# Norms ahead of the output projection, sums in PSUM, GpSimd without arithmetic, some weight units as whole fp32 products

## The chip, the cores and the metric

The kernel runs on the eight cores of one Trainium2 chip. Each core computes 128 of the 1024 tokens to the end, and the keys and values of all 1024 tokens for itself; the cores don't exchange anything. The time is that of the slowest core, in device microseconds. Each core has TensorE (PE in the profile), VectorE (DVE), ScalarE (ACT), GpSimd (POOL) and SyncE (SP), and each engine works through its own instructions in order.

## What is computed

One layer, in fp32, cut to what matters here:

```python
z = rmsnorm(h, mix_pre_norm) @ w_in                    # q, k, v, forget logits, g
att = fox_attention(q, k, v, log_f)                    # 8 heads, causal, bias c[t] - c[s]
gm = chunked_spatial_gating(g, gm_w_s, gm_b_s, gm_v_norm)
mixed = concatenate([rmsnorm(att, g_att), rmsnorm(gm, g_gm)])
h = h + rmsnorm(mixed @ w_out, mix_post_norm)
a, b = split(rmsnorm(h, ffn_pre_norm) @ w_ffn_in)
h = h + rmsnorm((silu(a) * b) @ w_ffn_out, ffn_post_norm)
e = rmsnorm(p @ w_ple, ple_norm)
h = h + sigmoid(rmsnorm(h) @ w_ple_gate) * e
```

## The kernel before

All weights come as 104 **units** of 128 x 1024 fp32, 512 KB each, in the order of use: keys 0 to 3, values 4 to 7, gv 8 to 11, queries 12 to 15, gu 16 to 19, the output projection 20 to 27 (first the gm rows, 20 to 23, then the attention rows, 24 to 27), ple 28 and 29, the FFN 30 to 95 in eleven chunks, and the gate 96 to 103. SyncE loads them in this order into raw slots (`raw`, L312): a ring of four, six places inside `xs` once each, and from unit 28 on twelve more (`raw_late`), which come free as attention lets go of its keys (`scores_done`) and values (`pv_done`). A load into a used slot waits until the unit in it is split (`split_made`), and everything behind it in SyncE's queue waits too.

A product with fp32 precision is made of three fp32r matmuls. ScalarE rounds a unit into its **high part** (L793), VectorE subtracts to get its **low part** (L1087), both in one of four `w_split` slots, and TensorE multiplies high by high, low by high and high by low (L423 to L425), six matmuls of 512 columns a unit. The activations are split in the same way. `high_units(u)` and `low_units(u)` in an engine's code are the places where it makes all parts up to unit u. For five units (`POOL_LOWS`) GpSimd makes the low part (L401).

**Attention** runs head by head: TensorE computes scores two heads ahead, VectorE adds the bias row and takes the maximum (L1226), ScalarE exponentiates (L902), TensorE turns the probabilities (L606), ScalarE and VectorE each move half of them (L909, L1235), TensorE multiplies by the values (L615). The bias rows are 512 KB broadcasts that GpSimd issues (L332) into five buffers; heads 5 to 7 reuse the first three. Between the heads stand the gm group's steps and the parts of units 20 to 23.

**The output projection** takes unnormed rows: gm is multiplied by its gain (L1257), turned and multiplied into banks 7 and 0; attention likewise (L1274) into banks 2 and 3. The norms' factors come behind it: ScalarE scales the gm sums on their way out of PSUM (L938), VectorE scales the attention sums and adds (L1290). For the next norm, `y_both` is y times both gains (L1293), where `gain_both` and `x_gained` are products that GpSimd makes (L389, L390); its quarters, with x added (L1307), are turned (L674), split and multiplied by the first FFN units, while GpSimd makes `y_post` (L408) and VectorE the h of the residual stream (L1320). The factor of the FFN's own norm is applied to the results of the chunks (L993, L1337).

**The gate** follows the FFN in the same manner: y_gm in quarters, turned, split, multiplied by units 96 to 103.

Names in the code that follows: `unit_used` counts units that TensorE has finished, `split_made` and `high_made` parts made, `AT[...]` is a unit's place in the stream of loads, `LAST_IN_X` that of unit 20.

## Time and profile before

| | us |
|---|---|
| median of 3 runs | 309.33 (309.08 to 310.62) |
| the profiled execution | 309.42 |
| its span, core 0, the slowest | 307.2 |
| spans of the eight cores | 299.3 to 307.2 |
| busy: TensorE, VectorE, ScalarE, GpSimd | 283.9, 221.1, 201.1, 38.8 |
| moved by DMA | 67.89 MB, mean 221 GB/s |

The span runs from the first to the last instruction of a core. A row of the timeline has the start, the duration, the engine, the line of the kernel, what it writes and reads, how many there are, and in brackets how long the engine was idle before it and what released it. Matmuls overlap: a row's duration is longer than the distance to the next. fp32 matmuls (not fp32r) leave two records each.

### The profile page before, as it was taken

The page shows a single profiled execution, that of the slowest core. Times are in us where ns is not written, and L with a number is a line of the kernel's source. Part 1 is how long each engine was busy: PE and PEld are TensorE (multiplying, and loading weights), DVE is VectorE, ACT ScalarE, POOL GpSimd, SP SyncE. Part 2 cuts the span into 40 slices and gives each one's busy share as a digit, 9 for nine tenths or more (in the row PEclk, how much of TensorE's full clock was granted, in tenths as well). Part 3 has the DMA queues.
Part 4 walks back from the last instruction along what each step waited for, and adds up shares of the span by engine and source line. Part 5 has one row for each costly group of instructions (what it writes and reads, how often), then busy time and mean ns, then how long its engine had stood idle before and what let it go on. Part 6 is the DMA issues. An engine that isn't in the chain of part 4 may idle for free.

```text
span 307.2 us, 3854 instructions; the slowest of 8 cores (299.3 to 307.2 us)
## 1 busy us (share of the span) xinstructions
PE 283.9 (92%) x1427; PEld 231.0 (75%) x1427; DVE 221.1 (72%) x248; ACT 201.1 (65%) x265; POOL 38.8 (13%) x46
## 2 busy tenths in 40 slices
PE   6899999999999999999399947889999999999994
PEld 5577788888888888889299735568887888888674
DVE  0889519937530059884575798889998999998885
ACT  2968316644512589965273943798889888888892
POOL 3120200000040000004044093300000000000042
PEclk9799999999999999999779995999999999999999
DMA  6999400042159996106967999999999999999201
GB/s 156 325 307 340 152 2 0 1 138 87 52 147 231 287 284 235 70 0 106 264 247 243 291 301 349 330 354 343 332 314 327 337 356 336 326 316 367 119 1 68
DMA packets 24514, 67.89 MB, mean 221 GB/s; under 512 B 2232, under 2 KB 8376, under 8 KB 24496
## 3 DMA queue, kind: packets, MB, share of 16 engines
q1 hardware_dynamic: 21936, 59.29, 59.1%
q0 software_dynamic: 2272, 7.83, 9.2%
q10 hardware_dynamic: 288, 0.52, 0.7%
q8 instruction: 11, 0.18, 0.2%
q14 instruction: 7, 0.06, 0.1%
HBM read 67.08 MB, written 0.56 MB: 220 GB/s over the span
## 4 chain that ended last, share of the span: by engine, by line
PE 76%; DVE 9%; DMA 5%; ACT 4%; issue 3%; POOL 1%; DVEq 0%; ACTq 0%
PE ps L423 22%; PE ps L425 21%; PE ps L424 21%; DMA bias<-c_scratch 3%; PE ps L615 2%; DMA head<-x_head 2%; ACT w_split L793 2%; DVE y_both L1307 2%; DVE w_split L1087 2%; PE ps L606 1%; DVE y_both L1293 1%; PE ps L475 1%; PE ps L473 1%; DVE h L1320 1%; POOL w_split L401 1%
## 5 line engine op out<-in xcount | busy, mean ns | idle before, releaser
L1087 DVE TENSOR_TENSOR w_split<-raw_late,w_split 128x1024 fp32r<-128x1024 f32 x55 | 65.6, 1221 | 5.4 <-ACT w_split L793 3.2
L1087 DVE TENSOR_TENSOR w_split<-raw,w_split 128x1024 fp32r<-128x1024 f32 x37 | 46.9, 1279 | 30.7 <-ACT w_split L793 30.2
L793 ACT ACTIVATE w_split<-raw_late 128x1024 fp32r<-128x1024 f32 x60 | 62.3, 1058 | 4.1 <-PE ps L425 4.1
L793 ACT ACTIVATE w_split<-raw 128x1024 fp32r<-128x1024 f32 x37 | 38.9, 1058 | 24.0 <-PE ps L425 22.1
L423 PE MATMUL ps<-w_split,h_t 128*128 128x512 f32 (+1 forms) x112 | 44.5, 398 | 1.9 <-POOL w_split L401 1.2
L425 PE MATMUL ps<-w_split,h_t 128*128 128x512 f32 (+1 forms) x112 | 42.6, 381 | 0.0
L424 PE MATMUL ps<-w_split,h_t 128*128 128x512 f32 (+1 forms) x112 | 42.5, 379 | 0.0
L423 PE MATMUL ps<-w_split,xs 128*128 128x512 f32 x88 | 34.4, 390 | 0.0
L425 PE MATMUL ps<-w_split,xs 128*128 128x512 f32 x88 | 34.3, 389 | 0.0
L424 PE MATMUL ps<-w_split,xs 128*128 128x512 f32 x88 | 34.2, 389 | 0.0
L401 POOL TENSOR_TENSOR w_split<-raw_late,w_split 128x1024 fp32r<-128x1024 f32 x5 | 13.3, 2661 | 114.8 <-ACT w_split L793 114.8
L423 PEld LDWEIGHTS ps<-w_split,h_t 128*128 128x128 f32 x112 | 21.4, 191 | 7.9 <-issue 1.7
L423 PE MATMUL ps<-xs,w_split 128*128 128x512 f32 x62 | 25.0, 403 | 0.0
L424 PE MATMUL ps<-xs,w_split 128*128 128x512 f32 x62 | 24.7, 398 | 0.0
L425 PE MATMUL ps<-xs,w_split 128*128 128x512 f32 x62 | 24.6, 397 | 0.0
L425 PEld LDWEIGHTS ps<-w_split,h_t 128*128 128x128 f32 x112 | 21.4, 191 | 4.2
L424 PEld LDWEIGHTS ps<-w_split,h_t 128*128 128x128 f32 x112 | 21.4, 191 | 3.2
L425 PEld LDWEIGHTS ps<-w_split,xs 128*128 128x128 f32 x88 | 16.5, 188 | 3.5
L423 PEld LDWEIGHTS ps<-w_split,xs 128*128 128x128 f32 x88 | 16.5, 188 | 3.4
L424 PEld LDWEIGHTS ps<-w_split,xs 128*128 128x128 f32 x88 | 16.5, 188 | 3.3
L902 ACT ACTIVATE probs<-probs,neg_max 128x1024 f32<-128x1024 f32 x8 | 9.2, 1151 | 12.9 <-DVE neg_max L1226 12.9
L423 PE MATMUL ps<-w_split,hid_t 128*128 128x512 f32 x44 | 17.3, 394 | 0.0
(212 smaller groups left out, 506.9 us busy)
## 6 DMA issues: line engine op xcount, KB each, us to landing
raw_late<-weights SPq DMA_DIRECT2D x60, 512.0 KB, 12.5
raw<-weights SPq DMA_DIRECT2D x37, 512.0 KB, 11.1
bias<-c_scratch POOLq DMA_DIRECT2D x8, 512.0 KB, 13.1
raw_late<-x_t SPq DMA_DIRECT2D x7, 512.0 KB, 13.0
raw_x<-weights SPq DMA_DIRECT2D x6, 512.0 KB, 14.1
raw<-weights ACTq DMA_DIRECT2D x2, 256.0 KB, 6.8
ws<-ws_t POOLq DMA_DIRECT2D x1, 512.0 KB, 8.3
x_own<-x SPq DMA_DIRECT2D x1, 512.0 KB, 6.8
```

Source lines behind the costliest of these rows:

```text
L401: pool.tensor_tensor(w[:, 1, :], raw[RAW[AT["w", u]][0]], w[:, 0, :].bitcast(fp32), ALU.subtract).then_inc(pool_split, 1)
L423: nc.tensor.matmul(bank, a_high, b_high, start=first, stop=False)
L424: nc.tensor.matmul(bank, a_low, b_high, start=False, stop=False)
L425: return nc.tensor.matmul(bank, a_high, b_low, start=False, stop=last)
L473: nc.tensor.matmul(rows[0:LOW_AT + HEADS], wf_split[:, k, :], xs[:, tok, 0, k, :], start=k == 0, stop=False, skip_group_check=True)
L475: mm = nc.tensor.matmul(rows[0:HEADS], wf_split[:, k, 0:HEADS], xs[:, tok, 1, k, :], start=False, stop=k == KT - 1, skip_group_check=True)
L606: mm = nc.tensor.transpose(ps[:, 4 + half, kb % 4 * P:(kb % 4 + 1) * P], probs[hd % 3][:, kb * P:(kb + 1) * P], ident[:, :])
L615: mm = nc.tensor.matmul(ps[:, 6, ch], probs_t[hd % 2][:, kb, :], values_sb[:, kb, ch], start=kb == 0, stop=kb == CHUNKS - 1)
L793: ins = act.activation(as_slot(slot, w_split[n % SPLIT_SLOTS][:, 0, :]), raw[slot], ACT.Copy)
L902: act.activation(probs[hd % 3][:, :], probs[hd % 3][:, :], ACT.Exp, scale=-1.0, bias=neg_max[:, hd:hd + 1], accum_out=row_sum[:, hd:hd + 1 ...
L1087: ins = dve.tensor_tensor(as_slot(slot, w[:, 1, :]), raw[slot], as_slot(slot, w[:, 0, :].bitcast(fp32)), ALU.subtract)
L1307: dve.scalar_tensor_tensor(out=dst[:, quarter], in0=rows[:, quarter], scalar=scale[:, 0:1], in1=residual[:, quarter], op0=ALU.mult, op1=AL ...
```

## The change

The norms of gm and of attention are applied to the rows ahead of the projection: mean square, root and reciprocal of each come before the turn, and gain and factor are multiplied in at once. Both groups then add up in the same PSUM banks (7 and 0), unit by unit, and the gm units run after the last head, none within head 7. ScalarE no longer copies gm sums out (L938), VectorE no longer adds (L1290). The squares of y are taken from PSUM; y_both reads PSUM and the post gain alone; the row add gives h itself, and the FFN's gain is applied per column of the turned rows, where they are split.

GpSimd makes no products and no low parts of units in this stretch; two small products at the very end and the setup stay. Its load of gain_mix moves behind the bias rows, and gain_ffn isn't loaded. Units 28, 29, 30 and 96 (`WHOLE`) aren't split: TensorE multiplies them as fp32, two matmuls of 512 columns for six. For this the first 256 columns of the turned rows are kept whole in `h_first`, and their split follows later. Units 31, 34 and 99 now get their low parts from VectorE. Three more raw slots (`raw_more`) hold units 21 to 23 first. The warm-up matmuls ahead of the gate are 20 instead of 32. Factors 1/n move into the squares.

Cut to what the prediction speaks of:

```diff
-POOL_LOWS = (U_PLE + 1, U_FFN, U_FFN + 1, U_FFN + 4, U_GATE + 3)
-WARM_UP, KEEP_WARM = 45, 32
+WHOLE = (U_PLE, U_PLE + 1, U_FFN, U_GATE)
+WARM_UP, KEEP_WARM = 45, 20
...
+MORE_SLOT = VALUE_SLOT + VALUE_SLOTS
+SLOTS = MORE_SLOT + 3
...
-            free.extendleft(reversed(range(KEY_SLOT, SLOTS)))
+            free.extendleft(reversed(range(KEY_SLOT, MORE_SLOT)))
+        if i == max(once) + 1:
+            free.extendleft(reversed(range(MORE_SLOT, SLOTS)))
...
+                elif before is not None and STREAM[before][1] in WHOLE:
+                    sp.wait_ge(unit_used, STREAM[before][1] + 1)
                 elif before is not None:
                     sp.wait_ge(split_made, before + 1)
+                elif slot > MORE_SLOT:
+                    sp.wait_ge(split_made, LAST_IN_X + 1)
+                elif slot == MORE_SLOT:
+                    sp.wait_ge(unit_used, U_GU + 4)
...
-                    pool.wait_ge(split_made, LAST_IN_X + 1)
-                    row(gain_mix, gains[G_MIX:G_MIX + 1, :], gain_mix_in)
                 if hd >= len(bias):
                     pool.wait_ge(scored, hd - len(bias) + 1)
                 row(bias[hd % len(bias)], c_scratch[hd:hd + 1, :], bias_in[hd % len(bias)])
+            pool.wait_ge(split_made, LAST_IN_X + 1)
+            row(gain_mix, gains[G_MIX:G_MIX + 1, :], gain_mix_in)
...
-            row(gain_ffn, gains[G_FFN:G_FFN + 1, :], gain_ffn_in)
             pool.wait_ge(unit_used, U_GU + 4)
             row(gain_ffn_post, gains[G_FFN_POST:G_FFN_POST + 1, :], gain_ffn_post_in)
-            pool.wait_ge(gain_post_in, 16)
-            pool.wait_ge(gain_ffn_in, 16)
-            pool.wait_ge(x_own_in, 16)
-            pool.tensor_tensor(gain_both[:, :], gain_post[:, :], gain_ffn[:, :], ALU.mult).then_inc(products_made, 1)
-            pool.tensor_tensor(x_gained[:, :], x_own[:, :], gain_ffn[:, :], ALU.mult).then_inc(products_made, 1)
-            pool.wait_ge(p_high_made, 1)
-            pool.tensor_tensor(p_split[:, 1, :, :], p_raw[:, :, :], p_split[:, 0, :, :].bitcast(fp32), ALU.subtract
-                               ).then_inc(p_ready, 1)
             pool.wait_ge(p_turned, 2 * HEADS)
             row(gain_ple, gains[G_PLE:G_PLE + 1, :], gain_ple_in)
-            def low_part(u):
-                pool.wait_ge(high_made, AT["w", u] + 1)
-                w = w_split[u % SPLIT_SLOTS]
-                pool.tensor_tensor(w[:, 1, :], raw[RAW[AT["w", u]][0]], w[:, 0, :].bitcast(fp32), ALU.subtract
-                                   ).then_inc(pool_split, 1)
-            for u in POOL_LOWS[:3]:
-                low_part(u)
...
-            pool.wait_ge(pv_done, HEADS)
-            pool.wait_ge(y_made, 2)
-            pool.tensor_tensor(y_post[:, :], y[:, :], gain_post[:, :], ALU.mult).then_inc(y_post_ready, 1)
-            for u in POOL_LOWS[3:]:
-                low_part(u)
...
+            def mixed_out(u, n, c, rows_of):
+                w = unit_ready(u)
+                for half in range(2):
+                    k = 2 * n + half
+                    mm = half_unit(Y_BANKS[c], rows_of(k), w, half, u < U_OUT_ATT and k == 0, u >= U_OUT_ATT and k == 3)
+                mm.then_inc(unit_used, 1)
...
-                w = unit_ready(U_PLE + k)
+                w = whole_unit(U_PLE + k)
                 for c in range(2):
-                    mm = half_unit(4 + c, (p_split[:, 0, k, :], p_split[:, 1, k, :]), w, c, k == 0, k == 1)
+                    mm = nc.tensor.matmul(ps[:, 4 + c, :], p_raw[:, k, :], w[:, c * BANK:(c + 1) * BANK],
+                                          start=k == 0, stop=k == 1)
...
+            def rows_first(src, u, bank, banks, ready, turned, first_made, split):
+                turn_quarter(src, 0, banks[0], ready, turned)
+                turn_quarter(src, 1, banks[1], ready, turned)
+                for k in range(2):
+                    pe.wait_ge(first_made, k + 1)
+                    mm = nc.tensor.matmul(ps[:, bank, :], h_first[:, k, :], whole_unit(u)[:, k * BANK:(k + 1) * BANK],
+                                          start=k == 0, stop=False)
+                    turn_quarter(src, 2 + k, banks[2 + k], ready, turned)
+                mm.then_inc(unit_used, 1)
+                for n in range(1, 4):
+                    w = unit_ready(u + n)
+                    for half in range(2):
+                        k = 2 * n + half
+                        pe.wait_ge(split, k - 1)
+                        mm = half_unit(bank, rows_t(k), w, half, False, k == KT - 1)
+                    mm.then_inc(unit_used, 1)
...
+                if n == 5:
+                    root("gm", gm_squared, gm_rooted)
...
+                if n == 6:
+                    dve.wait_ge(gm_rooted, 1)
+                    inverse("gm")
                     dve.wait_ge(gain_mix_in, 16)
-                    dve.tensor_tensor(gv[:, :], gm[:, :], gain_mix[:, D_ATT:D_MODEL], ALU.mult).then_inc(gm_ready, 1)
+                    dve.scalar_tensor_tensor(out=gv[:, :], in0=gm[:, :], scalar=stat["gm"][2][:, 0:1],
+                                             in1=gain_mix[:, D_ATT:D_MODEL], op0=ALU.mult, op1=ALU.mult).then_inc(gm_ready, 1)
...
-            def gm_out(c):
-                act.wait_ge(unit_used, U_OUT_GM + 2 * c + 2)
-                if c == 0:
-                    act.wait_ge(gm_rstd_ready, 1)
-                act.activation(y_gm[:, c * BANK:(c + 1) * BANK], ps[:, (7, 0)[c], :], ACT.Copy, scale=stat["gm"][2][:, 0:1]
-                               ).then_inc(gm_out_done, 1)
...
-                dve.scalar_tensor_tensor(out=y[:, half], in0=ps[:, 2 + c, :], scalar=stat["att"][2][:, 0:1], in1=y_gm[:, half],
-                                         op0=ALU.mult, op1=ALU.add).then_inc(y_made, 1)
-                dve.wait_ge(y_made, c + 1)
-                step(dve.tensor_tensor(y_both[:, half], y[:, half], gain_both[:, half], ALU.mult))
+                dve.wait_ge(y_squared, c + 1)
+                step(dve.tensor_tensor(y_both[:, half], ps[:, Y_BANKS[c], :], gain_post[:, half], ALU.mult))
```

On GpSimd, from the load of p to the end of the loads; before, the bias rows stand behind gain_mix:

```order
L374 DMA p_raw<-p_t 128x256
L332 DMA gain_mix<-gains 128x1024
L332 DMA bias_91<-c_scratch 128x1024
L332 DMA bias_92<-c_scratch 128x1024
L332 DMA bias_93<-c_scratch 128x1024
L332 DMA gain_post<-gains 128x1024
L332 DMA gain_ffn<-gains 128x1024
L332 DMA gain_ffn_post<-gains 128x1024
L389 TENSOR_TENSOR gain_both<-gain_post,gain_ffn 128x1024
L390 TENSOR_TENSOR x_gained<-x_own,gain_ffn 128x1024
L392 TENSOR_TENSOR p_split<-p_raw,p_split 128x256
```

After:

```order
L403 DMA p_raw<-p_t 128x256
L361 DMA bias_94<-c_scratch 128x1024
L361 DMA bias_95<-c_scratch 128x1024
L361 DMA bias_96<-c_scratch 128x1024
L361 DMA gain_mix<-gains 128x1024
L361 DMA gain_post<-gains 128x1024
L361 DMA gain_ffn_post<-gains 128x1024
L361 DMA gain_ple<-gains 128x1024
```

The three bias rows have moved ahead of gain_mix, gain_ffn is gone, and so are the three products.

On VectorE, from the first y to the end of the rows' split; `raw_late` rows are low parts of units. Before:

```order
L1087 TENSOR_TENSOR w_split_49<-raw_late_57,w_split_49 128x1024
L1290 SCALAR_TENSOR_TENSOR y<-ps,stats,y_gm 128x512
L1293 TENSOR_TENSOR y_both<-y,gain_both 128x512
L1290 SCALAR_TENSOR_TENSOR y<-ps,stats,y_gm 128x512
L1293 TENSOR_TENSOR y_both<-y,gain_both 128x512
L1101 RECIPROCAL stats<-stats 128x1
L1307 SCALAR_TENSOR_TENSOR y_both<-y_both,stats,x_gained 128x256 x3
L1302 TENSOR_TENSOR h_t<-ps,h_t 128x256
L1307 SCALAR_TENSOR_TENSOR y_both<-y_both,stats,x_gained 128x256
L1302 TENSOR_TENSOR h_t<-ps,h_t 128x256 x2
L1087 TENSOR_TENSOR w_split_49<-raw_late_61,w_split_49 128x1024
L1302 TENSOR_TENSOR h_t<-ps,h_t 128x256
```

After:

```order
L1098 TENSOR_TENSOR w_split_49<-raw_late_60,w_split_49 128x1024
L1297 TENSOR_TENSOR y_both<-ps,gain_post 128x512
L1098 TENSOR_TENSOR w_split_50<-raw_late_61,w_split_50 128x1024
L1297 TENSOR_TENSOR y_both<-ps,gain_post 128x512
L1112 RECIPROCAL stats<-stats 128x1
L1305 SCALAR_TENSOR_TENSOR h<-y_both,stats,x_own 128x256 x4
L1098 TENSOR_TENSOR w_split_51<-raw_late_62,w_split_51 128x1024
L1320 SCALAR_TENSOR_TENSOR h_t<-ps,head,h_t 128x128 x6
L1098 TENSOR_TENSOR w_split_52<-raw_late_63,w_split_52 128x1024
L1311 TENSOR_TENSOR h_t<-h_first,h_t 128x256
```

The two reads of y are gone, the four row adds stand together and write h, the low parts of two more units stand between, and the split of the first block of h_t comes last.

On TensorE, at the entry of the FFN (L423 to L425 are the three matmuls of a split product). Before, with the last matmul of ple ahead:

```order
L425 MATMUL ps<-w_split_50,p_split 128x512
L674 MATMUL ps<-ident,y_both 128x128 x6
L423 MATMUL ps<-w_split_51,h_t 128x512
L424 MATMUL ps<-w_split_51,h_t 128x512
L425 MATMUL ps<-w_split_51,h_t 128x512
L423 MATMUL ps<-w_split_51,h_t 128x512
L424 MATMUL ps<-w_split_51,h_t 128x512
L425 MATMUL ps<-w_split_51,h_t 128x512
L674 MATMUL ps<-ident,y_both 128x128 x2
L423 MATMUL ps<-w_split_52,h_t 128x512
L424 MATMUL ps<-w_split_52,h_t 128x512
```

After, with the last matmul of the attention rows ahead:

```order
L429 MATMUL ps<-w_split_52,att_t 128x512
L681 MATMUL ps<-raw_late_57,p_raw 128x512 x2
L681 MATMUL ps<-raw_late_58,p_raw 128x512 x2
L688 MATMUL ps<-ident,h 128x128 x4
L702 MATMUL ps<-raw_late_59,h_first 128x512
L688 MATMUL ps<-ident,h 128x128 x2
L702 MATMUL ps<-raw_late_59,h_first 128x512
L688 MATMUL ps<-ident,h 128x128 x2
L427 MATMUL ps<-w_split_49,h_t 128x512
L428 MATMUL ps<-w_split_49,h_t 128x512
```

The ple and first FFN units are multiplied whole, and the last two turns stand between the two whole products of unit 30.

## Rows read from the trace of the kernel before

**Rows 1.** the cores: span from first to last instruction, mean granted TensorE clock

```profile
core 0: 307.2 us, clock 0.972
...
core 5: 305.9 us, clock 0.982
```

**Rows 2.** stages: busy us (count) of PE, PEld, DVE, ACT, POOL; PEclk, DMA share, GB/s

```profile
138.00:150.00 12.00, 8.93 (x73) 8.08 (x72) 4.12 (x6) 4.84 (x9) 3.64 (x7) 1.00 0.74 159
150.00:160.00 10.00, 7.75 (x47) 7.07 (x48) 8.10 (x12) 6.81 (x12) 1.81 (x1) 0.66 0.81 283
...
176.00:188.00 12.00, 5.84 (x27) 4.26 (x25) 11.83 (x11) 4.90 (x11) 10.01 (x4) 0.83 0.98 318
...
206.00:285.00 79.00, 79.00 (x357) 64.61 (x357) 73.41 (x77) 66.15 (x79) 0.00 (x0) 1.00 1.00 336
```

**Rows 3.** timeline of GpSimd, the loads in attention

```profile
138.16 0.53 POOL L332 DMA_DIRECT2D gain_mix<-gains  x1 [28.28 <-DVE w_split L1087]
138.68 1.57 POOL L332 DMA_DIRECT2D bias<-c_scratch  x3
```

**Rows 4.** timeline of VectorE, unit 20's low part and the score of head 5

```profile
136.64 1.22 DVE L1087 TENSOR_TENSOR w_split<-raw_x,w_split 128x1024 fp32r<-128x1024 f32 x1
...
149.22 1.22 DVE L1226 CUSTOM_DVE_ANT_0 probs<-ps,bias 128x1024 f32<-128x1024 f32 x1 [7.88 <-DMA bias<-c_scratch]
```

**Rows 5.** timeline of TensorE around the hole in attention

```profile
143.10 1.05 PE L606 MATMUL ps<-ident,probs 128*128 128x128 f32 x8
...
145.04 1.89 PE L615 MATMUL ps<-values_sb,probs_t 128*128 128x64 f32 x16
152.25 1.11 PE L621 MATMUL ps<-ident,gv 128*128 128x128 f32 x4 [5.32 <-DVE gv L1257]
...
156.78 1.89 PE L615 MATMUL ps<-values_sb,probs_t 128*128 128x64 f32 x16
```

**Rows 6.** timeline of VectorE, the norm behind the projection, then that behind the FFN

```profile
176.08 0.74 DVE L1290 SCALAR_TENSOR_TENSOR y<-ps,stats,y_gm 128x512 f32<-128x512 f32 x1
176.86 2.18 DVE L1293 TENSOR_TENSOR y_both<-y,gain_both 128x512 f32<-128x512 f32 x1
...
182.05 5.44 DVE L1307 SCALAR_TENSOR_TENSOR y_both<-y_both,stats,x_gained 128x256 f32<-128x256 f32 x3
...
286.58 1.42 DVE L1370 TENSOR_TENSOR y_both<-ps,gain_ffn_post 128x512 f32<-128x512 f32 x2 [1.03 <-ACT junk L1018]
...
288.23 1.28 DVE L1307 SCALAR_TENSOR_TENSOR y_gm<-y_both,stats,h 128x256 f32<-128x256 f32 x3
```

**Rows 7.** timeline of TensorE: projection's last product, unit 36, warm-up behind the FFN

```profile
177.22 0.39 PE L425 MATMUL ps<-w_split,att_t 128*128 128x512 f32 x1
...
201.46 0.48 PE L423 MATMUL ps<-w_split,h_t 128*128 128x512 f32 x1
...
286.24 1.96 PE L458 MATMUL ps<-ident_bf 128*128 128x128 bf16 x32
```

**Rows 8.** the tile raw, its loads over the whole span

```profile
DMA to landing us min/median/max: 3.0/10.2/21.6
```

**Rows 9.** chain of waits, start and us: eight fp32 matmuls of 128 columns

```profile
43.30 1.78 PE ps L492 x16
```

**Rows 10.** timeline at the gate: first turns, unit 99's low part, its first product

```profile
288.77 1.23 PE L674 MATMUL ps<-ident,y_gm 128*128 128x128 f32 x6 [0.57 <-DVE y_gm L1307]
...
292.40 3.27 POOL L401 TENSOR_TENSOR w_split<-raw_late,w_split 128x1024 fp32r<-128x1024 f32 x1 [96.39 <-ACT w_split L793]
...
295.81 0.47 PE L423 MATMUL ps<-w_split,h_t 128*128 128x512 f32 x1 [0.64 <-POOL w_split L401]
```

**Rows 11.** timeline of VectorE, the first score: of core 0, then of core 5

```profile
127.50 1.22 DVE L1226 CUSTOM_DVE_ANT_0 probs<-ps,bias 128x1024 f32<-128x1024 f32 x1
...
128.85 1.23 DVE L1226 CUSTOM_DVE_ANT_0 probs<-ps,bias 128x1024 f32<-128x1024 f32 x1
```

**Rows 12.** timeline of SyncE, the first loads into raw_late

```profile
162.03 7.19 SPq L312 DMA_DIRECT2D raw_late<-weights  x12
```

More of the change, by code:

```diff
@@ L1022, in _ @@
[L1022 to L1028 removed]
+                if c == 0:
+                    act.wait_ge(y2_squared, 1)
+                    step(act.activation(stat["y2"][0], y_part[:, 0:1], ACT.Identity, bias=eps[:, 0:1]))
```

345 lines of the change are left out of this document (165 added, 180 removed).

## The prediction

> **What bounds the kernel now.** I read the cores first, then the stages, then the engines around each stretch in which TensorE isn't full. Core 0 is the slowest at 307.2 us; core 5 has 305.9 [rows 1]. By stages, TensorE is full to 138 us and again from 206 to 285. Between them it misses 3.1 of 12 us, then 2.3 of 10 at a granted clock of 0.66, then 6.2 of 12 (176 to 188) [rows 2]. So what can be won lies between 138 and 206 and after 285. From 206 to 285 the DMA is full too, at 336 GB/s [rows 2]: TensorE and the transfers are close to each other, and what is won ahead of 206 holds only if the weights keep up.
>
> The first hole is attention. GpSimd issues its DMAs in order. The load of gain_mix waits until VectorE has made the low part of unit 20 (136.64 to 137.8 [rows 4]) and goes out at 138.16; the bias rows of heads 5 to 7 stand behind it, from 138.68 [rows 3]. VectorE sits idle for 7.88 us until the first is there, at 149.22 [rows 4]. TensorE runs out of work at 145.04 + 1.73 = 146.8, starts again at 152.25, and at half clock: the turn of gv, the turn of a head and a head's scores take 156.78 - 152.25 = 4.5 us, where a turn and scores at full clock took 145.04 - 143.10 = 1.9, and the gv turn has half as many transposes as a head's, so 0.4 more [rows 5].
>
> The second hole is the norm behind the output projection. GpSimd computes there, and VectorE's instructions that read two SBUF tiles stretch: y_both takes 2.18 us where the like one after the FFN takes 0.71 (1.42 for two), and three quarters of the row add take 5.44 where they take 1.28. An instruction with one operand in PSUM stays at 0.74 [rows 6]. The last product of the projection starts at 177.22, and unit 36, from which the FFN runs steadily, at 201.46 [rows 7].
>
> **Attention.** The bias rows now stand ahead of gain_mix and wait only for scores 0, 1 and 2: they go out near 129, 130 and 134. Such a row needed 149.2 - 138.7 = 10.5 us with another ahead of it and more behind; they are wanted at 141, 145 and 149, so 12 us or more are there. Removed: 5.5 us of stall (146.8 to 152.25) and 2.1 of half clock (4.5 - 2.4), together 7.6. The first out unit, which filled a gap at head 7, moves behind the loop: the sum of work stays. Added: ScalarE makes the gm root, with a table load, 1.6 us, ahead of move_first(6), which head 7's turn waits for. By my count of ScalarE's queue (score 7 near 150.3, exp to 151.7, root to 153.3, copy to 153.9) TensorE waits about 1.0. After the loop the att chain (mean square, root, reciprocal, product) now lies in front of the turn of att_gained, about 3.2 us, under three out units of 1.4 each: hidden; what is late next is att_split, for VectorE first makes units 24 and 25: 0.4 more than before. Sum: -7.6 + 1.4 = **-6.2**.
>
> Units 21 to 23 are now loaded into new slots, 22 and 23 only when unit 20 is split (137.8). ScalarE wants 22 at about 142. Loads into such slots landed in 3.0 us at the fastest, 10.2 in the median and 21.6 at the longest [rows 8]. The DMA is nearly idle then, so I take about 5, near the fast end, though gain_mix competes. ScalarE has about 3 us of room until exp(5) is wanted: nothing at 5, 3 us lost at the median, and 0 to 3 for the range. gain_mix itself is wanted near 152.
>
> **Norm and FFN entry.** Before: from the projection's end, 177.22 + 0.23, to unit 36 at 201.46: 24.0 us [rows 7]. After, along TensorE: the two ple units as whole fp32 products, four matmuls of 512 columns. Their price isn't in the trace. The nearest rows are 8 fp32 matmuls of 128 columns in 1.78 us, 0.22 each [rows 9]; four times the columns, 0.89. The lower end is two passes at the pitch of the split products: a unit takes (286.24 - 201.46) / 60 = 1.41 us [rows 7], so a product 0.235, and two 0.47. I take 0.9, since 0.22 for 128 columns is what column time would give. That is 3.6 us for ple (2.8 before). Under it lies the y norm: squares from PSUM, y_both at 0.7, root, four row adds at 0.43; the first quarter is there 0.7 + 0.7 + 0.3 + 0.2 + 0.4 = 2.3 us after the projection ends. Then two turns and the copy of the first block 0.5, the whole unit 30 with two turns 1.8 + 0.5, units 31 to 33 4.2, a wait of 0.1, units 34 and 35 2.8, the hidden turn 0.2. Sum 3.6 + 0.5 + 2.3 + 4.2 + 0.1 + 2.8 + 0.2 = 13.7, so **-10.3**. The wait for silu (the h norm from about 7 us after the projection, root, two high parts, a table load of 1.3) ends within a few tenths of the hidden turn; if h is late this is the first to show. With fp32 at 0.47 the sum is 1.5 better at most; with 1.3 a matmul 2.4 worse.
>
> The Trainium skill, "FP8 and Floating Point Precision", TensorE Precision Notes, says that true FP32 takes four passes through the array. By that rule a whole unit is eight passes against six products, and the four whole units would cost TensorE 4 x 2 x 0.235 = 1.9 us more, against which stand 4 high and 4 low parts saved; by the lower end they would gain 1.9. The row of 0.22 for 128 columns is on the side of the rule.
>
> **The gate.** TensorE waits until 295.81 for the low part of unit 99 that GpSimd makes in 3.27 us from 292.40 [rows 10]. VectorE makes it now, by about 291. The turns start at 288.77 [rows 10]; a copy of 128 columns later, at 289.5, the whole unit 96 can start. With two turns it takes 1.8 + 0.4, units 97 and 98 take 2.8, and unit 99 starts at 294.5 where it was 295.81: **-1.3**. Tail unchanged; GpSimd's two small products stay there.
>
> **The sum.** -6.2 - 10.3 - 1.3 = -17.8 on core 0: 289.4. But core 5 began its first score at 128.85, core 0 at 127.50 [rows 1, 11]; core 0 was last only because its bias rows came later than core 5's. That difference is gone with the wait, so core 5 ends last: +1.35, 290.8. For handoffs not counted +0.6: 291.4. The profiled execution took 309.42 at a span of 307.2, so 2.2 lie around it: **293.6**. Its time and the median of the three runs, 309.33, are the same within 0.1.
>
> **Rival 1, weights bind the FFN.** Late units are loaded one after the other from 162.03 on [rows 12] in before, and from about 138 in after, since the extra slots free the queue. 512 KB at 336 GB/s are 1.56 us, a unit's products 1.41. Unit 95, the last of the FFN, is the 74th from unit 22, and four gain rows come between: 78 x 1.56 = 122 us, to 260. Unit 36 starts at 177.45 - 6.2 + 13.7 = 184.95, so unit 95 would be used at 184.95 + 59 x 1.41 = 268.1, and wants to be there 2.5 earlier for its two parts, 265.6. So 5 us are left, and it binds from 1.64 a transfer (320 GB/s). At 1.70 it ends 5 later: 298.6. For it speaks that rows of before came slowly (159 GB/s in 138 to 150 with the bias rows [rows 2]); against it 336 over 79 us. It would give 295 to 299. The Trainium skill, "SBUF — State Buffer", Summary: rules for kernel authors, reckons with about 358 GB/s from HBM; by that, an estimate, a transfer takes 1.46 us and 12 us are left instead of 5, which would all but rule this rival out. The row of 336 is lower.
>
> **Rival 2, a short drop of the clock.** Fewer warm-up matmuls ahead of the gate (20 for 32) leave TensorE idle about 1.3 us instead of 0.6. In attention an idle time of 5.5 us brought half clock. Four us at half clock cost 2: 295.6.
>
> **Rival 3, slower than before.** ScalarE's high part of unit 22 stands ahead of exp(5), and its load starts only at 137.8. If it lands late, attention stops with everything behind it. Wanted at 142 with 3 us of room; each us later counts one, plus 2 of half clock. The 15.9 us of gain forecast are gone when it lands 14 us beyond that, near 159.5: 21.7 us for the load, about the longest seen, 21.6, which fell into a full DMA [rows 8]. It would give 310 to 313.
>
> **Rival 4, the change does little.** If attention were bound by something behind the bias rows, only the norm and the gate would gain: 309.4 - 11.6 = 298 to 300 with the handoffs. In 138 to 150 VectorE is busy for 4.1 us and ScalarE for 4.8 [rows 2], so I see nothing of that kind.
>
> **Chances.** Forecast 0.62 (291 to 295.5), rival 1 0.18, rival 2 0.08, rival 4 0.07, rival 3 0.03, faster than 291 0.02. The range from 290.5 to 299 leaves out about 0.11. A measurement of this kernel can tell about 0.5%, 1.5 us: faster 0.96, within 0.01, slower 0.03.
>
> **What would show it.** Right: no idle of VectorE before bias rows; TensorE's clock near 1.0 from 138 to 190; y_both near 0.7; unit 36 near 185 on core 0; FFN of 84 us; cores within 2 us. Rival 1: ScalarE waiting for raw_late in the FFN, most behind 230. The whole products show their price directly: 0.9 or 0.47. Wrong in attention: an idle time of ScalarE ahead of w_split<-raw_more, or of VectorE ahead of gv<-gm,stats,gain_mix.

## The result and the profile after

| | before | after |
|---|---|---|
| median, us | 309.34 (309.08 to 310.62), 4 runs | 301.05 (299.32 to 303.70), 4 runs |
| ratio, 95% interval | | 0.9729 (0.9660 to 0.9798) |
| profiled execution, us | 309.42 | 301.87 |
| its slowest core, span | core 0, 307.2 | core 1, 300.1 |
| busy on it: TensorE, VectorE, ScalarE, GpSimd | 283.9, 221.1, 201.1, 38.8 | 282.4, 208.9, 196.4, 15.2 |
| DMA | 67.89 MB, 221 GB/s | 67.37 MB, 224 GB/s |

The changed kernel is faster by 8.3 us, where 15.7 were forecast, and it misses the forecast range by 2 us. Executions in which a die ran at a lower clock, and one that lay over 1.5% above the fastest of its kernel, are left out of all medians and ratios here. The cores of the profiled execution:

```profile
core 0: 294.0 us, clock 0.986
core 1: 300.1 us, clock 0.976
core 2: 296.5 us, clock 0.988
...
core 5: 299.5 us, clock 0.982
```

They are 6 us apart, though no core waits for another. To see where, I cut each core's timeline at six starts: the first score, the projection's last product, the first turn of a hidden chunk (L719; in before L691), the warm-up matmuls behind the FFN, the first turn of y_gm, the gate's sigmoid. The five stretches are the differences of these starts:

| us | attention | norm, entry | FFN | to the turns | gate |
|---|---|---|---|---|---|
| before, core 0 | 49.7 | 24.1 | 85.0 | 2.5 | 11.8 |
| before, all cores | 43.8 to 49.7 | 23.6 to 24.1 | 84.9 to 85.0 | 2.5 | 11.8 |
| forecast | 43.5 | 13.7 | 85.0 | 2.5 | 10.5 |
| after, core 1 | 46.8 | 13.8 | 85.7 | 6.3 | 13.2 |
| after, all cores | 42.6 to 46.8 | 13.8 | 85.7 to 88.9 | 5.6 to 6.3 | 12.2 to 13.4 |

The forecast span is core 5's 291.4. Against it core 1 began its first score 1.2 earlier (127.64 for 128.85), lost 3.3 in attention, 0.1 in the norm, 0.7 in the FFN and 6.5 from its end to the sigmoid, and did not need the 0.6 for handoffs: 8.8, and the span is 8.7 longer.

**The norm came as forecast.** TensorE on core 1, answering to [rows 7]:

```profile
174.41 0.39 PE L429 MATMUL ps<-w_split,att_t 128*128 128x512 f32 x1
174.64 3.59 PE L681 MATMUL ps<-raw_late,p_raw 128*128 128x512 f32 x8
178.07 0.60 PE L688 MATMUL ps<-ident,h 128*128 128x128 f32 x4
178.91 1.13 PE L702 MATMUL ps<-raw_late,h_first 128*128 128x512 f32 x2 [0.24 <-ACT h_first L982]
```

Eight records are four fp32 matmuls of 512 columns: 3.59 / 4 = 0.90 each, as taken from the 0.22 for 128 columns. VectorE on core 1, answering to [rows 6]:

```profile
175.56 0.69 DVE L1297 TENSOR_TENSOR y_both<-ps,gain_post 128x512 f32<-128x512 f32 x1
176.29 0.16 DVE L1112 RECIPROCAL stats<-stats 128x1 f32<-128x1 f32 x1
176.49 1.67 DVE L1305 SCALAR_TENSOR_TENSOR h<-y_both,stats,x_own 128x256 f32<-128x256 f32 x4
```

y_both takes 0.69 for 2.18, and four quarters of the row add 1.67, where three took 5.44.

**In attention a load came late.** ScalarE, then TensorE, on core 1:

```profile
141.54 0.57 ACT L932 ACTIVATE probs_t<-ps 128x512 f32<-128x512 f32 x1
146.71 1.06 ACT L812 ACTIVATE w_split<-raw_more 128x1024 fp32r<-128x1024 f32 x1 [4.60 <-DMA raw_more<-weights]
147.67 1.13 ACT L925 ACTIVATE probs<-probs,neg_max 128x1024 f32<-128x1024 f32 x1
```

```profile
145.18 1.89 PE L622 MATMUL ps<-values_sb,probs_t 128*128 128x64 f32 x16
149.52 1.94 PE L613 MATMUL ps<-ident,probs 128*128 128x128 f32 x8 [2.45 <-ACT probs_t L932]
151.11 0.77 PE L597 MATMUL ps<-keys,q_high 128*128 128x512 f32 x1
```

Unit 22, wanted at 142.1, is there at 146.7. That is the sign the prediction named for "wrong in attention". TensorE stalls for 2.45 us, and the turn then takes 1.94 where it took 1.05 in [rows 5]. Core 5 stalled for 1.16 us and took 44.3; the other six had no such stall and took 42.6 to 42.7.

**The weights bind.** Stages of core 1, with the columns of [rows 2]:

```profile
138.00:150.00 12.00, 9.55 (x78) 8.72 (x77) 6.91 (x11) 6.58 (x13) 1.57 (x3) 0.97 0.85 255
150.00:160.00 10.00, 9.42 (x70) 8.65 (x69) 6.13 (x10) 6.57 (x10) 0.53 (x1) 0.87 1.02 296
160.00:206.00 46.00, 45.66 (x210) 35.10 (x210) 38.01 (x50) 35.62 (x55) 0.00 (x0) 1.00 1.00 340
206.00:269.20 63.20, 62.90 (x283) 51.28 (x281) 57.26 (x60) 51.89 (x62) 0.00 (x0) 1.00 1.01 329
138.00:269.20 131.20, 127.53 (x636) 103.75 (x634) 108.31 (x129) 100.65 (x139) 2.09 (x4) 0.99 0.99 323
```

The DMA is full from 150 on, and moves 323 GB/s over the whole stretch. ScalarE's waits for weights in the FFN lie behind 230, as rival 1 said: 3.0 us on this core and 10.9 us on core 2. Two lines of the page say the same: the chain that ended last goes through DMA for 18% of the span (5% before), and a weight load now takes about 18 us to land, so by my estimate some eleven are under way at a time (18 / 1.62).

```profile
PE 70%; DMA 18%; ACT 5%; DVE 4%; issue 2%; SPq 0%; DVEq 0%; ACTq 0%
...
raw_late<-weights SPq DMA_DIRECT2D x48, 512.0 KB, 18.8
raw<-weights SPq DMA_DIRECT2D x34, 512.0 KB, 17.8
```

**The gate's entry.** ScalarE on core 1 at the end of the FFN, whose last product starts at 273.71:

```profile
269.24 1.06 ACT L812 ACTIVATE w_split<-raw_late 128x1024 fp32r<-128x1024 f32 x1 [0.49 <-DMA raw_late<-weights]
270.20 0.36 ACT L1014 ACTIVATE hid_t<-ps 128x256 fp32r<-128x256 f32 x1
272.42 1.06 ACT L812 ACTIVATE w_split<-raw_more 128x1024 fp32r<-128x1024 f32 x1 [1.84 <-DMA raw_more<-weights]
274.41 1.06 ACT L812 ACTIVATE w_split<-raw_more 128x1024 fp32r<-128x1024 f32 x1 [0.94 <-DMA raw_more<-weights]
275.49 1.28 ACT L828 ACT_TABLE_LOAD   x1
276.78 0.29 ACT L828 ACTIVATE stats<-stats,eps 128x1 f32<-128x1 f32 x1
276.98 0.58 ACT L1032 ACTIVATE junk<-ps 128x512 bf16<-128x512 f32 x1
```

The row at 269.24 is unit 95, the last of the FFN, and it waited for its load. Behind it stand the high parts of 97 and 98 (96 is multiplied whole), each waiting for its own load, and only then the root of e with its table load and the squares of y2 (L1032), which the norm ahead of the turns needs. In before only the high part of 96 stood ahead of that root, and it did not wait (core 0, whose FFN ended at 286.24):

```profile
282.61 1.05 ACT L793 ACTIVATE w_split<-raw_late 128x1024 fp32r<-128x1024 f32 x1
283.68 1.28 ACT L806 ACT_TABLE_LOAD   x1
...
285.76 0.60 ACT L1018 ACTIVATE junk<-ps 128x512 bf16<-128x512 f32 x1 [0.48 <-PE ps L425]
```

TensorE on core 1, answering to [rows 10]:

```profile
273.94 1.29 PE L465 MATMUL ps<-ident_bf 128*128 128x128 bf16 x20
280.26 1.12 PE L688 MATMUL ps<-ident,y_gm 128*128 128x128 f32 x4 [5.03 <-DVE y_gm L1305]
281.31 2.08 PE L702 MATMUL ps<-raw_late,h_first 128*128 128x512 f32 x2
283.18 0.63 PE L688 MATMUL ps<-ident,y_gm 128*128 128x128 f32 x2
283.61 1.92 PE L702 MATMUL ps<-raw_late,h_first 128*128 128x512 f32 x2
```

It is idle for 5.03 us, and the whole products, 1.13 at full clock (at 178.91), take 2.08 and 1.92. The granted clock is at its lower level there, 1.2 instead of 2.4 GHz:

```profile
280.26:285.60 5.34, 5.34 (x12) 2.62 (x13) 3.03 (x6) 1.21 (x4) 0.00 (x0) 0.50 0.00 0
```

### The profile page after: what moved, and what is told of

Read it like the earlier page. It is cut to its first block, busy times and chain, and to the rows that moved or that the text cites. A ratio compares the mean times of both kernels' runs of the same rounds, so it can differ in the third digit from the quotient of the medians.

```text
span 300.1 us, 3808 instructions; the slowest of 8 cores (294.0 to 300.1 us)
## 1 busy us (share of the span) xinstructions
PE 282.4 (94%) x1407; PEld 228.4 (76%) x1407; DVE 208.9 (70%) x249; ACT 196.4 (65%) x265; POOL 15.2 (5%) x36
## 2 busy tenths in 40 slices
DMA packets 24370, 67.37 MB, mean 224 GB/s; under 512 B 2216, under 2 KB 8360, under 8 KB 24352
## 4 chain that ended last, share of the span: by engine, by line
PE 70%; DMA 18%; ACT 5%; DVE 4%; issue 2%; SPq 0%; DVEq 0%; ACTq 0%
PE ps L427 19%; PE ps L428 19%; PE ps L429 18%; DMA raw_more<-weights 9%; DMA raw<-weights 6%; DMA head<-x_head 2%; PE ps L702 2%; DVE w_split L1098 2%; PE ps L613 1%; PE ps L482 1%; PE ps L480 1%; PE ps L622 1%; PE ps L681 1%; ACT w_split L812 1%; PE ps L523 1%
## 5 line engine op out<-in xcount | busy, mean ns | idle before, releaser
L1098 DVE TENSOR_TENSOR w_split<-raw,w_split 128x1024 fp32r<-128x1024 f32 x34 | 40.7, 1220 | 26.8 <-ACT w_split L812 26.6
L1098 DVE TENSOR_TENSOR w_split<-raw_late,w_split 128x1024 fp32r<-128x1024 f32 x44 | 53.0, 1223 | 5.6 <-ACT w_split L812 4.7
L812 ACT ACTIVATE w_split<-raw_late 128x1024 fp32r<-128x1024 f32 x44 | 46.1, 1058 | 6.8 <-DMA raw_late<-weights 3.0
L812 ACT ACTIVATE w_split<-raw 128x1024 fp32r<-128x1024 f32 x34 | 35.3, 1054 | 17.5 <-PE ps L429 17.4
L427 PE MATMUL ps<-w_split,h_t 128*128 128x512 f32 (+1 forms) x108 | 41.7, 387 | 0.0
L429 PE MATMUL ps<-w_split,h_t 128*128 128x512 f32 (+1 forms) x108 | 40.5, 375 | 0.0
L428 PE MATMUL ps<-w_split,h_t 128*128 128x512 f32 (+1 forms) x108 | 40.4, 374 | 0.0
L427 PE MATMUL ps<-xs,w_split 128*128 128x512 f32 x62 | 24.6, 397 | 0.0
L428 PE MATMUL ps<-xs,w_split 128*128 128x512 f32 x62 | 24.4, 394 | 0.0
L429 PE MATMUL ps<-xs,w_split 128*128 128x512 f32 x62 | 24.3, 392 | 0.0
L1098 DVE TENSOR_TENSOR w_split<-raw_more,w_split 128x1024 fp32r<-128x1024 f32 x15 | 18.1, 1221 | 8.0 <-ACT w_split L812 7.9
L429 PEld LDWEIGHTS ps<-w_split,h_t 128*128 128x128 f32 x108 | 20.3, 188 | 3.9
L427 PEld LDWEIGHTS ps<-w_split,h_t 128*128 128x128 f32 x108 | 20.5, 190 | 3.5 <-DVE w_split L1098 0.2
L428 PEld LDWEIGHTS ps<-w_split,h_t 128*128 128x128 f32 x108 | 20.4, 189 | 3.3
L812 ACT ACTIVATE w_split<-raw_more 128x1024 fp32r<-128x1024 f32 x15 | 15.6, 1056 | 8.0 <-DMA raw_more<-weights 7.4
## 6 DMA issues: line engine op xcount, KB each, us to landing
raw<-weights SPq DMA_DIRECT2D x34, 512.0 KB, 17.8
ws<-ws_t POOLq DMA_DIRECT2D x1, 512.0 KB, 11.7
```

Source lines behind the costliest of these rows:

```text
L427: nc.tensor.matmul(bank, a_high, b_high, start=first, stop=False)
L428: nc.tensor.matmul(bank, a_low, b_high, start=False, stop=False)
L429: return nc.tensor.matmul(bank, a_high, b_low, start=False, stop=last)
L812: ins = act.activation(as_slot(slot, w_split[SPLIT[n][0]][:, 0, :]), raw[slot], ACT.Copy)
L1098: ins = dve.tensor_tensor(as_slot(slot, w[:, 1, :]), raw[slot], as_slot(slot, w[:, 0, :].bitcast(fp32)), ALU.subtract)
```

## The experiments

My theory had four parts: a late load of unit 22 stalls attention on some cores; the weights bind the FFN; the order on ScalarE's queue holds up the gate's entry; the clock costs the rest of the gate. The first group takes them one at a time, from the changed kernel. Each ratio is against the kernel before on the same chip.

**The first out steps later.** ScalarE's and VectorE's parts of units 22 and 23 move behind later heads:

```diff
-    OUT_GM_STEPS = (1, 2, 3, 5)
+    OUT_GM_STEPS = (1, 2, 5, 6)
```

> One edit to the changed kernel: ScalarE and VectorE make the parts of units 22 and 23 at heads 5 and 6 instead of 3 and 5 (OUT_GM_STEPS). Theory, late unit 22: in the changed kernel ScalarE waits up to 4.6 us for the load of unit 22 at head 3, and on two of eight cores TensorE stops behind it (from the first score to the last product of the projection 46.8 and 44.3 us, 42.6 to 42.7 on the others). With four heads' time for the load, 3.7 us more each, no core waits: 42.7 +- 0.4 on all eight, the ScalarE wait for raw_more gone from attention, and the time 0 to 2 us shorter, since the slowest core is now one of these two in some executions. Rival, TensorE's stop comes from the queue order (root and table load at head 5): then the two cores stay at 44 or more and the others grow by 1, since the parts now stand near the root.

Measured: 299.92 us (299.03 to 303.10), ratio 0.974 (0.964 to 0.984; by the medians alone 0.969). Attention took 43.3 us on all eight cores and none stalled on unit 22, so the late load is what stalled core 1. But the time can't be told from that of the changed kernel: 0.7 is lost on the undisturbed cores, and the later stretches (FFN 85.4 to 87.8, entry 5.3 to 5.9) are as they were.

**The norm first at the gate's entry.** The root of e and the squares of y2 stand ahead of the high parts of 97 to 99, on VectorE the norm ahead of their low parts:

```diff
-            high_units(U_GATE + 3)
             root("e", e_squared, e_rooted)
...
-            high_units(U_GATE + 4)
+            high_units(U_GATE + 2)
             first_rows(h2_turned, H2_BANKS[0], h2_first_made, lambda k: 1.0)
             for q in range(1, 4):
+                if q > 1:
+                    high_units(U_GATE + q + 1)
```

> One edit to the changed kernel: ScalarE's root of the e norm (with its table load) and the y2 norm come ahead of the high parts of gate units 97 to 99, which are now made one by one between the first turned rows; VectorE's low parts likewise. Theory, ScalarE's queue: the 5.6 to 6.3 us from the FFN's end to the gate's first turn, where the kernel before has 2.5, come from high parts of 97 and 98 standing ahead of the norm and waiting for their loads. Then this stretch is 2.5 to 3.0, TensorE's clock stays at full speed, the stretch from the first turn to the gate's first sigmoid falls from 12.2..13.4 to 11.5..12, and the time is 4 to 5 us shorter: ratio to before about 0.957. Rival, the wait is on TensorE's side or the weights: the gate's units land so late that the wait only moves behind the turns: the sum of both stretches stays near 19, ratio 0.97.

Measured: 298.41 us, ratio 0.9635 (0.9554 to 0.9716). The entry fell from 5.6 to 6.3 to 2.8 us on all cores, the gate to 11.2 to 12.5; the FFN stayed at 85.5 to 90.3. On core 0 the queue now reads:

```profile
269.78 1.28 ACT L828 ACT_TABLE_LOAD   x1
271.08 0.29 ACT L828 ACTIVATE stats<-stats,eps 128x1 f32<-128x1 f32 x1
272.78 0.60 ACT L1031 ACTIVATE junk<-ps 128x512 bf16<-128x512 f32 x1 [1.41 <-PE ps L429]
...
274.75 1.04 ACT L812 ACTIVATE w_split<-raw_more 128x1024 fp32r<-128x1024 f32 x1
```

The squares wait only for the FFN's last product. So the entry's loss comes from what stands ahead in the queue. The time fell by 2.6 us by the medians, where 4 to 5 were expected, and the two intervals overlap; on four cores the clock still fell in the gate. The pair of runs on one chip below is the firmer measure.

**Fewer bytes.** Of units 50 to 103 except 96 only 768 of 1024 columns are loaded, which leaves that part of the weights out of the computation:

```diff
+                if kind == "w" and n >= U_FFN + 20 and n != U_GATE:
+                    sp.dma_start(raw[slot][:, 0:768], weights[n][:, 0:768]).then_inc(raw_in[slot], 16)
+                else:
```

> One edit to the changed kernel: units 50 to 103 (without 96) are loaded with 768 of their 1024 columns; the rest of the slot keeps older data, so the arithmetic stays and 25% of the late bytes is gone. Theory, the weights bind late: the FFN stretch (hidden turn 0 to the end) is 85.7 to 88.9 us in the changed kernel and 85.0 in the one before; it becomes 85.0 on all cores, ScalarE's waits for raw, raw_late and raw_more in the FFN go, and the stretch to the gate's first turn falls from about 6 to 3.3: what is left over 2.5 is the order alone. Time 4 to 6 us shorter, ratio near 0.955. Rival, order alone: the FFN stretch shrinks to 85.0, but the stretch to the first turn stays at 5 or more and the clock still falls in the gate: ratio 0.965.

Measured: ratio 0.9557 (0.9443 to 0.9670), from two executions only, 293.97 us (the profiled one) and 297.71. In the second one core took 295.9 us at a granted clock of 0.974, where the others took 287.7 to 291.3; a stall in attention would look like that, but there is no trace of it. In the profiled one the FFN took 84.7 to 84.9 us on all cores, and ScalarE's waits for weights in it are gone on all eight. The entry fell to 3.3 us though its order was untouched: only with late weights does that order cost 3 us; with weights there it costs 3.3 - 2.8 = 0.5. Even that is given back: the gate took 10.8 on the three cores that kept the clock, and 11.2 with the norm first.

**Keeping the clock.** 110 matmuls instead of 20 behind the FFN, so that TensorE stays busy through the entry:

```diff
-WARM_UP, KEEP_WARM = 45, 20
+WARM_UP, KEEP_WARM = 45, 110
```

> One edit to the changed kernel: 110 warm-up matmuls instead of 20 between FFN and gate, about 6 us of work in a gap of 5 to 6.5. Theory, clock: the granted clock falls to half in the gate because TensorE is idle for about 5 us, and this costs what the stretch from the first turn to the first sigmoid has over 11: with full clock it falls from 12.2..13.4 to about 11.2, and the time by 1 to 2 us, ratio 0.967; the stretch to the first turn stays near 6. Rival, the gate's stretch is set by late parts, not by the clock: no change.

Measured: 300.70 us, ratio 0.9713 (0.9658 to 0.9769), where 0.967 was expected. The gate took 10.7 us on all eight cores instead of 12.2 to 13.4. So the clock costs 1.5 to 2.6 us there. The median does not show it. The 110 matmuls themselves fill the entry, 6.15 us on every core with no idle time behind them, so part of the gain is spent on them; the FFN was at 86.3 to 89.6 in the profiled execution (85.7 to 88.9 in that of the changed kernel), and the intervals overlap.

The second group starts at before, to price two parts of the change alone, and then puts the causes together.

**Before, with the bias rows first.**

```diff
-                    pool.wait_ge(split_made, LAST_IN_X + 1)
-                    row(gain_mix, gains[G_MIX:G_MIX + 1, :], gain_mix_in)
                 if hd >= len(bias):
...
+            pool.wait_ge(split_made, LAST_IN_X + 1)
+            row(gain_mix, gains[G_MIX:G_MIX + 1, :], gain_mix_in)
             row(gain_post, gains[G_POST:G_POST + 1, :], gain_post_in)
```

> Before with one change: gain_mix is loaded behind the bias rows instead of between the fifth and the sixth. My theory (the bias rows that stand behind gain_mix in GpSimd's queue stop attention): VectorE's idle ahead of a score's bias (7.88 us in before) goes, TensorE's stall of 5.5 us and its half clock go, and the stretch from the first score to the projection's last product falls from 49.7 us on the slowest core to 43 to 44 on all cores; time about 310.4 - 4 to 6 = 304 to 306. Rival (weights bind the FFN): attention falls by as much, but no slots are freed for the transfers, so the FFN stretch grows from 85.0 by as much as attention gives and the time stays at 309 to 310. Rival (gain_mix itself is late): gv waits for it behind 150 and attention falls by under 3 us.

Measured: 303.18 us, ratio 0.9778 (0.9745 to 0.9811), a little below the 304 to 306 expected. Attention took 42.0 to 42.1 us on all cores and TensorE did not stall. GpSimd's issues and VectorE's gv on core 5, the slowest:

```profile
135.53 0.53 POOL L332 DMA_DIRECT2D bias<-c_scratch  x1 [3.25 <-DVE neg_max L1226]
139.73 0.53 POOL L332 DMA_DIRECT2D gain_mix<-gains  x1 [3.68 <-DVE w_split L1087]
```

```profile
146.29 0.69 DVE L1257 TENSOR_TENSOR gv<-gm,gain_mix 128x512 f32<-128x512 f32 x1 [0.39 <-DMA gain_mix<-gains]
```

The FFN stayed at 84.9 to 85.0 and ScalarE did not wait for a weight in it, though units 22 and 23 have no extra slots here: with a norm of 24 us the weights have time. This one move of two lines gives nearly as much (6.6 us) as the whole change (8.3).

**Before, with GpSimd's low parts and y_post on VectorE.**

```diff
-POOL_LOWS = (U_PLE + 1, U_FFN, U_FFN + 1, U_FFN + 4, U_GATE + 3)
+POOL_LOWS = ()
...
-            pool.tensor_tensor(y_post[:, :], y[:, :], gain_post[:, :], ALU.mult).then_inc(y_post_ready, 1)
...
+            dve.tensor_tensor(y_post[:, :], y[:, :], gain_post[:, :], ALU.mult).then_inc(y_post_ready, 1)
             dve.wait_ge(y_post_ready, 1)
```

> Before with one change: the five low parts and the product y_post that GpSimd made are made by VectorE; its two small products of gains early stay. My theory (GpSimd's arithmetic stretches VectorE's two-operand SBUF instructions): y_both falls from 2.18 us to about 0.7, three quarters of the row add from 5.44 to about 1.3, and though VectorE has two to three low parts of 1.23 more ahead of them, the stretch from the projection's last product to the first hidden turn falls from 24.0 us to 19 to 22; and GpSimd's 3.27 us ahead of unit 99 in the gate go, so the gate falls from 11.8 by about 1. Time 305 to 308. Rival (those instructions are slow by themselves, for their operands lie in SBUF): y_both stays at 2.18 us and the stretch grows by the added low parts to about 27; time 311 to 314.

Measured: 306.91 us, ratio 0.9905 (0.9872 to 0.9937), 2.9 us less than before. VectorE on core 1:

```profile
177.08 0.69 DVE L1290 TENSOR_TENSOR y_both<-y,gain_both 128x512 f32<-128x512 f32 x1
177.80 1.22 DVE L1084 TENSOR_TENSOR w_split<-raw_late,w_split 128x1024 fp32r<-128x1024 f32 x1
...
181.14 1.27 DVE L1304 SCALAR_TENSOR_TENSOR y_both<-y_both,stats,x_gained 128x256 f32<-128x256 f32 x3
```

The same instructions on the same tiles take 0.69 for 2.18 and 1.27 for 5.44 [rows 6] once GpSimd computes nothing beside them. The norm's stretch fell to 19.7 to 21.9 us, with more work on VectorE. In the gate only 0.1 was won (11.7 for 11.8), where about 1 was expected of taking unit 99 from GpSimd. TensorE still waits for that low part, which now stands behind other work in VectorE's queue and begins at 292.29:

```profile
293.65 0.48 PE L420 MATMUL ps<-w_split,h_t 128*128 128x512 f32 x1 [0.74 <-DVE w_split L1084]
```

**All causes away at once.** The first three edits above together (later steps, norm first, fewer bytes, which leaves the same part of the weights out), and

```diff
-WARM_UP, KEEP_WARM = 45, 20
+WARM_UP, KEEP_WARM = 45, 40
```

> The changed kernel with every suspected loss taken away at once: the first out steps later (1, 2, 5, 6), norm work ahead of the high and low parts at the gate's entry, 40 instead of 20 matmuls to keep warm, and units 50 to 103 except 96 loaded with 768 of their 1024 columns (this part of the computation is left out). If these are the whole of the miss, the stages are as I predicted them: attention 43.3, norm 13.8, FFN 84.7 to 85.0, entry of the gate about 3, gate 10.7 to 11.3 on all cores, and the time is within the predicted 291 to 295.5 (293.6). If something else is late too, it stays above 296.

Measured: 292.78 us (292.19 to 293.07), ratio 0.9443 (0.9407 to 0.9478). The stretches were 43.3, 13.8 to 14.0, 84.7, 2.8 and 11.2 on all eight cores. That is the forecast's 293.6 to within a microsecond, but partly by luck: entry and gate took 14.0 where 13.0 were forecast, and the 0.6 kept for handoffs and 0.5 less in attention and FFN make up for it.

**Norm first and 40 to keep warm,** nothing left out. The diff of the norm's order from above, with

```diff
-WARM_UP, KEEP_WARM = 45, 20
+WARM_UP, KEEP_WARM = 45, 40
```

> The changed kernel with the norm work ahead of the high and low parts of units 97 to 99 at the gate's entry, and 40 matmuls to keep warm instead of 20; nothing is left out. With the order alone the gate took 11.2 us on four cores and 12.2 to 12.5 on the other four, at an idle time of 1.53 us ahead of the turns. If the clock made that difference, 20 more warm-up matmuls (1.1 us) leave about 0.4 us idle and the gate takes 11.2 or less on all eight cores; the FFN stays at 86 to 90 us because of the weights; time 296.5 to 298.5. If the difference has another cause, the gate stays split in two groups and the time is 298.4.

Measured: 298.11 us (297.75 to 298.46), ratio 0.9621 (0.9591 to 0.9650). The gate took 11.2 us on all eight cores, so the clock did split them; the time barely moved against 298.41. Its cores show why:

| us | attention | norm | FFN | sum |
|---|---|---|---|---|
| core 5 | 42.7 | 13.8 | 91.1 | 147.6 |
| core 6 | 50.7 | 13.8 | 84.7 | 149.2 |

Core 6 stalled in attention behind the load of unit 23, for which ScalarE waited 2.39 us: TensorE stood for 2.44 us and then ran at half clock until 167. Core 5 did not, and ScalarE waited for its weights instead. ScalarE's loads of weights over the whole span, core 5 and then core 6:

```profile
L812 ACT ACTIVATE w_split<-raw_late 128x1024 fp32r<-128x1024 f32 x44 | 46.2, 1058 | 13.2 <-DMA raw_late<-weights 11.5 <-PE ps L429 1.5
```

```profile
L812 ACT ACTIVATE w_split<-raw_late 128x1024 fp32r<-128x1024 f32 x44 | 46.0, 1058 | 4.3 <-PE ps L429 3.6 <-issue 0.6
```

The core that was late in attention found its weights there and ran the FFN in 84.7; the one on time waited 11.5 us for these and 2.9 for those in `raw`. Either way the two are within 1.6 us of each other at the FFN's end, counted from the first score.

**The changed kernel again, and the best version,** on one chip. The first has no edit; the second has the diffs of the later steps and of the norm's order, and 40 for 20, with nothing left out.

> The changed kernel itself, unedited, beside the best version, so that both stand against the same runs of before. My theory: its time is set by which core loses most of three things (a late load in attention, the weights in the FFN, the gate's entry); the entry is lost on every core: 5.6 to 6.3 us from the FFN's end to the turns on all eight cores again, 12.2 to 13.4 in the gate; the other two scatter, so that the FFN takes 85 to 91 and attention 42.7 to 50. Time 299 to 303. Rival (the first profile was an odd one): the entry or the FFN comes back to 2.5 to 3 or 85 on most cores and the time is under 296.

> The changed kernel with all three edits that leave nothing out: first out steps later (1, 2, 5, 6), norm work ahead of the high and low parts of units 97 to 99, 40 matmuls to keep warm. Attention 43.3 on all cores (no core stalls on unit 22 or 23 as one did in the version without the later steps, 50.7), norm 13.8 to 15, entry 2.8, gate 11.2; only the FFN's wait for weights stays, 86 to 90. If the weights bind as I think, what attention gives on the worst core is lost again in the FFN, and the time is 296.5 to 298; against the unedited changed kernel 3 to 5 us less. If the weights do not bind, it reaches 293 to 294, as the version with fewer bytes (292.78).

Measured: the changed kernel 302.76 us, ratio 0.9790 (0.9734 to 0.9846); the best version 298.05 us, ratio 0.9632 (0.9595 to 0.9669). The changed kernel's entry was 5.4 to 6.0 us on seven cores and 4.1 on the eighth (core 3, attention 51.1, FFN 84.9, the pattern of the table above); its median is near the upper end of the 299 to 303 expected. The best version took 43.3, 13.8, 86.5 to 91.0, 2.8 and 11.2: all stretches but the FFN are now the same on every core. Against the changed kernel that is 0.9632 / 0.9790 = 0.984 (0.977 to 0.991, from the two intervals added in squares). Against the norm first alone (0.9635) the other two edits gave nothing that can be measured.

The best version differs from the one with all causes away in the bytes alone. So the cost of the weights can be read from the two: 298.05 against 292.78, ratios of 0.9632 and 0.9443, 5 to 6 us, all of it in the FFN (86.5 to 91.0 against 84.7).

## Why the prediction was wrong

**Attention, the stall on the bias rows:** right. Moved alone it gave 6.6 us, and in the changed kernel the stretch fell from at most 49.7 to 42.6 or 42.7 on six cores (43.5 forecast). TensorE's wait at head 7 was 0.6, where 1.0 was counted.

**Unit 22's load, taken as nothing:** wrong on two cores of eight, and core 1, the slowest, was one of them. The load took 8.6 us, from 138.0, when core 1's unit 20 was split, to 146.7: between the 5 that I took and the median of 10.2 in [rows 8]. I had chosen the fast end because the DMA was nearly idle before; but the same semaphore also releases gain_mix and all that stood behind it, and the DMA's share is 0.85 in that stretch. The stall (2.45) was within the 0 to 3 kept for the range; with the half clock behind it the cost was 4.1. Unit 23, released with it, had no price in the sum, and cost 8.0 on core 6 of the version above.

**Norm and FFN entry:** right, 13.8 for 13.7, with each of its prices: 0.90 for a whole product's matmul, 0.69 for y_both, 1.67 for four row adds. The Trainium skill, "FP8 and Floating Point Precision", TensorE Precision Notes, has true FP32 take four passes through the array. By that rule a product takes, as an estimate, 4 x 0.235 = 0.94 us, and the trace agrees with 0.90.

**The weights, where the sum took nothing and gave rival 1 a chance of 0.18:** this is the step that failed. It had 78 transfers of 1.56 us from 138, unit 95 there at 260, and 5 us to spare (5.9 by its own figures). Unit 95 landed on core 1 at 269.2. In the 131.2 us to there 323 GB/s moved 42.4 MB, or 81 transfers of 0.524 MB: three more than counted. A bias row issued at 134.09 and pieces of later loads were under way too (that these are the three is my reading, not shown). And a transfer took 131.2 / 81 = 1.62 us, not 1.56: 138 to 160 ran at 255 and 296 GB/s, where I had put the FFN's 336 [rows 2]. Three gain rows were among the loads there and the DMA's share was 0.85 at first; which of the two made it slow isn't shown. Three transfers of 1.62 and 78 times 0.06 are the 9 us. My own bound for the rival, 1.64 a transfer, was nearly reached by the rate alone. I had also seen that 138 to 150 came slowly in before, and then let the steady rate stand for it. What it cost is the 5 to 6 us by which the best version stays behind the one with fewer bytes; in the changed kernel the gate's entry, about 3 us longer with late weights (5.6 to 6.3 for 3.3), comes on top.

The Trainium skill, "SBUF — State Buffer", Summary: rules for kernel authors, reckons with about 358 GB/s from HBM. By that figure alone this rival would have been nearly out; the measured 323 over 131 us and 336 over 79 us are lower, and they decide.

**The gate, -1.3:** wrong in sign. From the FFN's end to the sigmoid the cores took 17.8 (core 7) to 19.6 us (core 1), against 2.5 + 11.8 = 14.3 before: +3.5 to +5.3. I priced the low part of unit 99 and did not read what else had moved in ScalarE's queue: two high parts with waits for loads stood ahead of the root. With weights on time that costs 0.5, with late weights 3. The sum took all weights as on time, so the two errors are linked: what queues behind a load is as late as the load. The size of the term came near, for another reason than mine: with 110 warm-up matmuls the gate takes 10.7, 1.1 less than before, but moving unit 99 from GpSimd to VectorE gave only 0.1. What gives the rest wasn't taken apart; unit 96 as whole products is one candidate. With all causes away entry and gate together took 14.0, so only 0.3 of the 1.3 was won there.

**The clock (rival 2):** the idle time of 1.3 us that it names became 4.3 to 5.0 through the waits above, and the half clock cost 1.5 to 2.6, for 2 forecast.

**Rival 4** (attention bound by something else) is excluded by the bias rows moved alone. **Rival 3** (a late unit 22 stops attention and all behind it) came true in small: the load was late by 4.6 us and not by the 17 that it needed. Its own price, one us for each beyond the room and 2 for the half clock, fits core 1: 2.45 + 2 = 4.5 against 4.1.

The forecast's number is about what the kernel does without these losses, 292.78, with the gate's error hidden in it. It was the likeliest case's premise, weights on time, that did not hold.

## What to carry to other kernels

A saving ahead of a stretch that is near the DMA's limit is paid only up to the slack of the transfers, so count every byte under way from the moment the queue opens, broadcasts included, at the rate of that stretch and not at the best one. Behind an engine's instruction that waits for a load, look for work that others need and that doesn't depend on it; put the norm first and the weight parts behind it. When cores differ by microseconds in one stage and agree at the end, look for the resource that both wait for.
